# Output projection of a two-layer hybrid decoder trunk on eight cores: seven products of half matrices per pair of output chunks in place of eight

## The chip, the cores and the metric

One Trainium2 chip, all eight cores, each with its own slice of the batch and without traffic between cores. The metric is device time in microseconds of the slowest core.

## What is computed

Each of two layers normalises its input, projects it, runs three token mixers on parts of the columns, projects the concatenated mixer outputs back and adds the result to the residual stream. A gated feed-forward block with its own normalisation follows.

```python
mix = jnp.concatenate([y_pool, y_sconv, y_cconv], axis=-1)           # (B, T, D_MODEL)
x = x + jnp.einsum('btd,de->bte', mix, w_out.astype(mix.dtype))
h2 = rmsnorm(x, norm2_g)
up = jnp.einsum('btd,df->btf', h2, w_up.astype(h2.dtype))            # (B, T, 2*D_FF)
```

D_MODEL is 2048 and each core works on W = 1170 token columns, so `mix` is 16 slots of 128 features by 1170 columns in bf16, and the output projection has 16 output chunks of 128 features. Residual tiles `x` are 128 by 1170 in fp32.

## The kernel before

Every engine runs a program of its own in the order written, and semaphores join them. `pe_done`, `dve_done` and `act_done` are running counts of TensorE, VectorE and ScalarE, and `wait_ge(*dve_done.at(key))` waits until VectorE has got as far as the instruction that bears the key, with all that stands ahead of it. A name such as `("ev", "O", l, dc)` is the residual add of output chunk `dc` in layer `l`.

**The output projection ("O").** TensorE takes chunk after chunk: 16 mixer slots times three column blocks of 390, 48 matmuls into one of two three-bank PSUM tiles (L850). VectorE adds the tile to the residual tile in place (`x_add`, L1167). ScalarE squares the new tile into `E[dc % 2]` and writes the scaled copy `hB[:, dc, :]` in bf16 (`x_done`, L903 and L905), which is the input of the up-projection. VectorE sums the squares of the chunk before into `tb1` (`square_add`, L1179, key `n`). As `E` has two halves, ScalarE waits for the sum of the chunk two back before it squares again:

```python
if c > 2:
    act.wait_ge(*dve_done.at("n", norm, c - 2))
act.activation(out=(total if c == 0 else E[c % 2])[:, 0:n], in_=x[:, 0:n], func=AF.Square)
```

**Around it.** The last mixer tile of a layer, slot 11, is written by VectorE (L1404) when the projection has just started. After the projection come eight plain up-projection products of 48 matmuls (`proj` with key `U`, L672). The first of them waits before each of its 16 steps for `("h", norm, k)`, ScalarE's copy of chunk k. After it stand the norm sums (L702).

**The feed-forward stage** already multiplies by Strassen's identity in the Winograd form: per unit seven products P1 to P7 of eight steps and two matmuls of 293 columns each (L734), with weight sums on VectorE (`weight_sums`, L1204 to L1213), partial results copied out of PSUM by ScalarE (`quarter`, L969: `s1` after P1, `u2` after P6, `v` after P5) and quarters joined by VectorE (L1229, L1235, L1241). The order on TensorE is P1 of this unit, P3 and P4 of the one before, then P7, P6, P2, P5.

**Weights and residual tiles.** POOL's queue loads weights in order into a ring of 11 halves of 8 blocks (L608); an output pair (two chunks) takes four halves. SP's queue loads residual tiles and stores them after the add.

## Time and profile before

| | |
|---|---|
| median of 3 runs | 2932.1 us (2926.4 to 2935.9) |
| the profiled execution's own time | 2932.9 us |
| its span on the slowest core, core 7 | 2931.3 us |
| spans of the eight cores | 2920.2 to 2931.3 us |
| mean granted TensorE clock | 0.995 to 0.998 of 2.4 GHz |
| TensorE matmul busy, share of span | 98% |
| VectorE, ScalarE busy, share of span | 60%, 31% |

The span runs from the first to the last instruction of core 7. Durations of matmuls overlap their successors, so the pitch of a stream of them is read from a stretch's length divided by its count. Views name lines of the kernel: L850 is the output projection.

### The profile page before, as it was taken

What the parts mean: (1) busy time and instruction counts of PE and PEld (TensorE: products, weight loads), DVE (VectorE), ACT (ScalarE), POOL (GpSimd) and SP (SyncE); (2) the same over time, 40 slices, a digit from 0 to 9 for tenths busy, and PEclk for the clock granted to TensorE, in tenths of its full rate; (3) what the DMA queues carried; (4) which work ended last, traced back from release to release, by engine and by line L of the source; (5) the groups of instructions that cost most, each with busy time, mean ns of one, the idle gap of its engine ahead of it and who ended that gap; (6) DMA issues with size and microseconds to landing.
All of it is one profiled execution on the core that took longest, in us unless ns stands there. A gap on an engine that the chain in (4) does not pass through costs nothing.

```text
span 2931.3 us, 53157 instructions; the slowest of 8 cores (2920.2 to 2931.3 us)
## 1 busy us (share of the span) xinstructions
PE 2865.8 (98%) x20078; PEld 1877.1 (64%) x20078; DVE 1763.8 (60%) x1967; ACT 905.1 (31%) x1418; POOL 552.3 (19%) x646
## 2 busy tenths in 40 slices
PE   5999999999999999999999999999999999999998
PEld 2555555677765577765555555557777557777555
DVE  4886435588854488852258663357887447888213
ACT  4112132354521145531121202225444114454003
POOL 1111111222212122211111111122222112222110
PEclk9999999999999999999999999999999999999999
DMA  9988799978979977879898788998888998876863
GB/s 213 133 137 90 117 176 133 122 77 81 116 140 212 145 77 77 110 98 167 152 135 139 103 104 166 141 147 86 78 78 126 198 204 94 79 77 75 166 122 131
DMA packets 689915, 368.09 MB, mean 126 GB/s; under 512 B 522864, under 2 KB 653040, under 8 KB 688368
## 3 DMA queue, kind: packets, MB, share of 16 engines
q0 software_dynamic: 630304, 191.14, 68.1%
q1 hardware_dynamic: 49712, 162.23, 19.5%
q10 hardware_dynamic: 9648, 11.30, 1.6%
q8 instruction: 165, 2.70, 0.4%
q14 instruction: 86, 0.70, 0.1%
HBM read 468.03 MB, written 74.53 MB: 185 GB/s over the span
## 4 chain that ended last, share of the span: by engine, by line
PE 89%; DVE 4%; DMA 3%; issue 3%; ACT 1%; SPq 0%; DVEq 0%; POOL 0%; ACTq 0%; POOLq 0%
PE ps L734 38%; PE ps L794 22%; PE ps L672 19%; PE ps L850 9%; DMA sb_wr<-w_down 1%; DVE sb_mix L1285 1%; DMA sb_hR<-xT 1%; PE ps L892 1%; DMA sb_wr<-w_in 1%; DVE sb_ar L1355 0%; DVE sb_ar L1362 0%; DVE sb_tapv L1270 0%; DVE sb_mix L1463 0%; PE ps L885 0%; DVE sb_ar L1157 0%
## 5 line engine op out<-in xcount | busy, mean ns | idle before, releaser
L734 PE MATMUL ps<-sb_big,sb_ws 128*128 128x293 bf16 x5120 | 690.9, 289 | 0.0
L1157 DVE SCALAR_TENSOR_TENSOR sb_ar<-sb_ar,sb_vecs 128x1040 f32<-128x1040 f32 (+1 forms) x752 | 570.9, 821 | 51.5 <-ACT sb_ar L963 35.7
L734 PEld LDWEIGHTS ps<-sb_big,sb_ws 128*128 128x128 bf16 x5120 | 501.0, 98 | 151.4
L672 PE MATMUL ps<-sb_big,sb_wr 128*128 128x390 bf16 (+6 forms) x3168 | 536.3, 330 | 12.3 <-DVE sb_ar L1364 4.9
L794 PE MATMUL ps<-sb_mix,sb_wr 128*128 128x390 bf16 x3072 | 525.5, 329 | 8.8 <-DMA sb_wr<-w_down 3.5
L734 PE MATMUL ps<-sb_big,sb_wr 128*128 128x293 bf16 x3840 | 527.6, 289 | 1.4 <-ACT sb_ar L1096 1.4
L608 POOL DMA_DIRECT2D sb_wr<-w_up x336 | 298.0, 891 | 984.5 <-PE ps L734 752.8
L672 PEld LDWEIGHTS ps<-sb_big,sb_wr 128*128 128x128 bf16 x3168 | 303.6, 98 | 242.6 <-issue 19.3
L734 PEld LDWEIGHTS ps<-sb_big,sb_wr 128*128 128x128 bf16 x3840 | 375.7, 98 | 115.0 <-issue 1.8
L794 PEld LDWEIGHTS ps<-sb_mix,sb_wr 128*128 128x128 bf16 x3072 | 299.5, 98 | 224.3 <-issue 13.0
L963 ACT ACTIVATE sb_ar<-sb_ar,sb_vecs 128x1040 f32<-128x1040 f32 (+1 forms) x188 | 218.5, 1162 | 405.1 <-DVE sb_ar L1455 206.6
L1167 DVE TENSOR_TENSOR sb_hR<-ps,sb_hR 128x1170 f32<-128x1170 f32 x56 | 77.0, 1377 | 357.5 <-PE ps L794 306.5
L969 ACT ACTIVATE sb_ar<-ps 128x586 f32<-128x586 f32 x240 | 158.4, 660 | 390.2 <-PE ps L734 297.7
L850 PE MATMUL ps<-sb_mix,sb_wr 128*128 128x390 bf16 x1536 | 255.9, 328 | 0.0
L608 POOL DMA_DIRECT2D sb_wr<-w_down x168 | 124.5, 742 | 540.9 <-PE ps L794 406.5
L850 PEld LDWEIGHTS ps<-sb_mix,sb_wr 128*128 128x128 bf16 x1536 | 149.2, 97 | 106.4
L1167 DVE TENSOR_TENSOR sb_big<-ps,sb_big 128x1170 f32<-128x1170 f32 x38 | 52.2, 1377 | 240.8 <-PE ps L850 127.8
L608 POOL DMA_DIRECT2D sb_wr<-w_in x68 | 78.4, 1153 | 523.9 <-PE ps L672 433.7
L794 PE MATMUL ps<-sb_hR,sb_wr 128*128 128x390 bf16 x960 | 172.5, 330 | 3.5 <-DMA sb_wr<-w_down 1.6
L794 PEld LDWEIGHTS ps<-sb_hR,sb_wr 128*128 128x128 bf16 x960 | 93.9, 98 | 72.3 <-issue 6.9
L1241 DVE TENSOR_TENSOR sb_ar<-ps,sb_ar 128x586 f32<-128x586 f32 x80 | 61.5, 768 | 120.5 <-PE ps L734 120.5
L672 PE MATMUL ps<-sb_hR,sb_wr 128*128 128x390 bf16 x768 | 128.9, 328 | 0.0
(106 smaller groups left out, 1991.1 us busy)
## 6 DMA issues: line engine op xcount, KB each, us to landing
sb_wr<-w_up POOLq DMA_DIRECT2D x320, 256.0 KB, 6.4
sb_wr<-w_down POOLq DMA_DIRECT2D x168, 256.0 KB, 7.5
sb_wr<-w_in POOLq DMA_DIRECT2D x68, 512.0 KB, 8.3
xres<-sb_hR SPq DMA_DIRECT2D x56, 585.0 KB, 7.8
sb_hR<-xres SPq DMA_DIRECT2D x52, 585.0 KB, 9.4
sb_wr<-w_out POOLq DMA_DIRECT2D x64, 256.0 KB, 8.0
sb_big<-xres SPq DMA_DIRECT2D x26, 585.0 KB, 7.7
xres<-sb_big SPq DMA_DIRECT2D x24, 585.0 KB, 7.7
```

The lines of the kernel that those rows point to most:

```text
L608: pool.dma_start(out=dst, in_=src).then_inc(*w_in[half].hit(*key))
L672: ins = pe.matmul(ps[:, p0:p0 + n], lhsT=wr[:, half * 8 + k, :], rhs=src[:, k, c0:c0 + n], start=(k == 0), stop=(k == 15))
L734: ins = pe.matmul(ps[:, p0:p0 + HC // 2], lhsT=lhsT[:, k, :], rhs=rhs[:, k, c0:c0 + HC // 2], start=start and k == 0, stop=k == 7, skip_gr ...
L794: ins = pe.matmul(ps[:, p0:p0 + m], lhsT=w, rhs=act_slot(f0 + k)[:, c0:c0 + m], start=(n == 0), stop=(n == nf - 1))
L850: ins = pe.matmul(ps[:, p0:p0 + n], lhsT=w, rhs=slot(kslot[k])[:, c0:c0 + n], start=(j == 0), stop=(j == 15))
L892: ins = pe.matmul(ps[0:n, db * 512:db * 512 + 512], lhsT=act_slot(F_ROW + k)[:, c0:c0 + n], rhs=wrow[:, k, db * 512:db * 512 + 512], start ...
L963: act.activation(out=dst[:, lo:NK], in_=ext[:, e0:e0 + NK - lo], func=AF.Copy, scale=V((wname, 0), ci)).then_inc(*act_done.hit("t0", kind, ...
L969: act.activation(out=by2(dst), in_=two(ps), func=AF.Copy).then_inc(*act_done.hit(name, l, f))
L1157: v.scalar_tensor_tensor(out=d, in0=ext[:, at[t]:at[t] + dn], scalar=V((wname, t), ci), in1=d, op0=MUL, op1=ADD).then_inc(*dve_done.hit("c ...
L1167: v.tensor_tensor(out=by3(x), in0=spread(tile_of[key], W), in1=by3(x), op=ADD).then_inc(*dve_done.hit("ev", *key))
L1241: v.tensor_tensor(out=by2(E[1][:, 0:HC]), in0=two(pair(pairs_of(part, f)[1])), in1=by2(u2), op=ADD).then_inc(*dve_done.hit("C21", l, f))
L1285: v.tensor_tensor(out=prod, in0=windows(E[i % 2], VS + t0 * 16, n), in1=tap_weights(i, t0, n), op=MUL).then_inc(*dve_done.hit())
```

## The change

Output chunks 0 and 1 are computed as before. For each of the other seven pairs (two chunks: 256 output features) TensorE runs seven products of the halves. The mixer input is split into the slots 0 to 7 and 8 to 15 and into the lower 586 and the upper 586 of the 1170 columns (they overlap by two, which the adds leave out). VectorE prepares four differences of those parts once per layer (`mixed`: M3, M1, M2, M4, 32 subtractions of 128 by 586) in the place where the projection's input lay, and four weight sums per pair (`out_sums`). ScalarE copies `s1`, `u2` and `v` out of PSUM, three copies per pair. The residual add of a chunk, one instruction of 1170 columns before, becomes adds of 586, 584, 293 and 291 columns straight onto the residual tile (`out_c11`, `out_c22`, `out_last`). Residual tiles from chunk 4 on now share six places in turn instead of lying in a ring of 14, so that tile dc+5 is loaded when tile dc-1 has been stored and its copy made. Products P3 and P4 of the last pair go into the middle of the first up-projection product.

```diff
+            k = 16 * HC + (dc - 4) % 6 * W
+            return bigF[:, k:k + W]
...
+                freed = ("O", l, 1) if pr == 0 else ("P6" if c < 2 else "P4", "O", l, pr)
+                loads.append((("O", l, pr, c), w_wide(w_out_d, l, c * 4, 4, pr), 8, freed))
...
+    def out_pairs(pr):
+        return (3, 2, 1) if pr % 2 else (0, 1, 2)
...
                 if phase[0] == "O":
-                    if dc + 11 < 16:
-                        x_load(phase, dc + 11)
+                    if 4 < dc < 11:
+                        sp.wait_ge(*x_out[dc - 1].last())
+                        sp.wait_ge(*act_done.at("h", norm, dc - 1))
+                        x_load(phase, dc + 5)
...
+        def out_first(l, pr):
+            c, _, _ = out_pairs(pr)
+            out_landed(l, pr, 0)
+            claim((2 * c, 2 * c + 1), (dve_done, ("ev", "O", l, 2 * pr)))
+            out_product("P1", l, pr, pair(c), ow(l, pr, 0, 0), lower, True)
+        def out_middle(l, pr):
+            c, p7, p2 = out_pairs(pr)
+            pe.wait_ge(*dve_done.at("S3", "O", l, pr))
+            claim((2 * p7, 2 * p7 + 1), (dve_done, ("ev", "O", l, 2 * pr + 1)))
+            out_product("P7", l, pr, pair(p7), lambda k: summed(S3)[:, k, :], lambda k: M3[:, k, :], True)
+            pe.wait_ge(*dve_done.at("S2", "O", l, pr))
+            pe.wait_ge(*act_done.at("s1", "O", l, pr))
+            out_product("P6", l, pr, pair(c), lambda k: summed(S2)[:, k, :], lambda k: M2[:, k, :], False)
+            out_landed(l, pr, 1)
+            claim((2 * p2, 2 * p2 + 1), (dve_done, ("C11", "O", l, pr)))
+            out_product("P2", l, pr, pair(p2), ow(l, pr, 0, 1), lambda k: lower(8 + k), True)
+            pe.wait_ge(*act_done.at("u2", "O", l, pr))
+            out_product("P5", l, pr, pair(c), lambda k: summed(S1)[:, k, :], lambda k: M1[:, k, :], False)
+        def out_late(l, pr):
+            c, p7, _ = out_pairs(pr)
+            pe.wait_ge(*dve_done.at("S4", "O", l, pr))
+            pe.wait_ge(*act_done.at("v", "O", l, pr))
+            out_product("P3", l, pr, pair(c), lambda k: summed(S4)[:, k, :], lambda k: upper(8 + k), False)
+            pe.wait_ge(*dve_done.at("C22", "O", l, pr))
+            out_product("P4", l, pr, pair(p7), ow(l, pr, 1, 1), lambda k: M4[:, k, :], False)
...
+            for dc in range(2):
...
+            out_first(l, 1)
+            pe.wait_ge(*dve_done.at("M", l))
+            out_middle(l, 1)
+            for pr in range(2, 8):
+                out_first(l, pr)
+                out_late(l, pr - 1)
+                out_middle(l, pr)
+            turn["tile"] += turn["tile"] % 2
             for f in PLAIN:
                 for side in range(2):
                     first = f == PLAIN[0] and side == 0
-                    proj(("U", l, f, side), LO, ("h", 2 * l + 1) if first else None)
+                    proj(("U", l, f, side), LO, ("h", 2 * l + 1) if first else None, (lambda: out_late(l, 7)) if first else None)
...
+            def out_quarter(name, product, freed, pr, dst):
+                act.wait_ge(*pe_done.at(product, "O", l, pr))
+                if pr > 1:
+                    act.wait_ge(*dve_done.at(*freed))
+                act.activation(out=by2(dst), in_=two(pair(out_pairs(pr)[0])), func=AF.Copy).then_inc(*act_done.hit(name, "O", l, pr))
+            for pr in range(8):
+                n = pr + 1
+                if 0 < pr < 7:
+                    out_quarter("s1", "P1", ("C11", "O", l, pr), n, s1)
+                out_x(2 * pr)
+                if 0 < pr < 7:
+                    out_quarter("u2", "P6", ("ev", "O", l, 2 * pr + 1), n, u2)
+                out_x(2 * pr + 1)
+                if 0 < pr < 7:
+                    out_quarter("v", "P5", ("Cv", "O", l, pr), n, vv)
+                if pr == 0:
+                    act.wait_ge(*dve_done.at("M", l))
+                    out_quarter("s1", "P1", None, 1, s1)
+                    out_quarter("u2", "P6", None, 1, u2)
+                    out_quarter("v", "P5", None, 1, vv)
...
+            def mixed():
+                js = (2, 3, 4, 5, 6, 7, 1, 0)
+                for name, dst, a, b in (("M3", M3, lambda j: upper(8 + j), upper), ("M1", M1, upper, lower),
+                                        ("M2", M2, lambda j: upper(8 + j), lambda j: M1[:, j, :]),
+                                        ("M", M4, lambda j: lower(8 + j), lambda j: M2[:, j, :])):
...
+                        v.tensor_tensor(out=dst[:, j, :], in0=a(j), in1=b(j), op=SUB).then_inc(*dve_done.hit(name, l))
...
+            def add_lower(x, src, *key):
+                v.wait_ge(*dve_done.last())
+                v.tensor_tensor(out=by2(x[:, 0:HC]), in0=src, in1=by2(x[:, 0:HC]), op=ADD).then_inc(*dve_done.hit(*key))
+            def add_upper(x, ps, *key):
+                v.wait_ge(*dve_done.last())
+                for c0, c1, p0 in ((2, HC // 2, 2), (HC // 2, HC, 512)):
+                    d = x[:, W - HC + c0:W - HC + c1]
+                    v.tensor_tensor(out=d, in0=ps[:, p0:p0 + c1 - c0], in1=d, op=ADD).then_inc(*dve_done.hit(*key))
+            def out_c11(pr):
+                x = x_tile(("O", l), 2 * pr)
+                v.wait_ge(*x_in[2 * pr].at("O", l))
+                v.wait_ge(*act_done.at("s1", "O", l, pr))
+                add_lower(x, by2(s1), "s1", "O", l, pr)
+                v.wait_ge(*pe_done.at("P2", "O", l, pr))
+                add_lower(x, two(pair(out_pairs(pr)[2])), "C11", "O", l, pr)
+            def out_c22(pr):
+                x = x_tile(("O", l), 2 * pr + 1)
+                v.wait_ge(*x_in[2 * pr + 1].at("O", l))
+                v.wait_ge(*pe_done.at("P7", "O", l, pr))
+                add_upper(x, pair(out_pairs(pr)[1]), "C22", "O", l, pr)
+                v.wait_ge(*act_done.at("v", "O", l, pr))
+                v.wait_ge(*dve_done.last())
+                v.tensor_tensor(out=x[:, HC:W], in0=vv[:, 2 * HC - W:HC], in1=x[:, HC:W], op=ADD).then_inc(*dve_done.hit("Cv", "O", l, pr))
+            def out_last(pr):
+                x = x_tile(("O", l), 2 * pr + 1)
+                v.wait_ge(*act_done.at("u2", "O", l, pr))
+                add_lower(x, by2(u2), "u2", "O", l, pr)
+                v.wait_ge(*pe_done.at("P3", "O", l, pr))
+                add_upper(x_tile(("O", l), 2 * pr), pair(out_pairs(pr)[0]), "ev", "O", l, 2 * pr)
+                v.wait_ge(*pe_done.at("P4", "O", l, pr))
+                add_lower(x, two(pair(out_pairs(pr)[1])), "ev", "O", l, 2 * pr + 1)
+            norm = 2 * l + 1
+            mixed()
+            out_sums(1)
+            for dc in range(2):
+                x_add(("O", l), dc)
+            out_c11(1)
+            out_c22(1)
+            out_sums(2)
+            for pr in range(1, 8):
+                out_last(pr)
+                if pr < 7:
+                    out_c11(pr + 1)
+                for dc in (2 * pr - 2, 2 * pr - 1):
+                    if dc > 0:
+                        square_add(norm, dc, tb1[:, 0:W])
+                if pr < 7:
+                    out_c22(pr + 1)
+                if pr < 6:
+                    out_sums(pr + 2)
+            for dc in (14, 15):
+                square_add(norm, dc, tb1[:, 0:W])
```

The last loop above stands behind `mixed()`, `out_sums(1)`, `x_add` of chunks 0 and 1, `out_c11(1)`, `out_c22(1)` and `out_sums(2)`. `out_x(dc)` on ScalarE waits for `("ev", "O", l, dc)` and calls `x_done`, which is unchanged.

ScalarE's program in layer 0, before, chunks 4 to 6: a square (L903) and a copy (L905) per chunk.

```order
L903 ACTIVATE sb_ar<-sb_big 128x1170 [waits vector_done]
L905 ACTIVATE sb_hR<-sb_big,sb_vecs 128x1170
L903 ACTIVATE sb_ar<-sb_big 128x1170 [waits vector_done]
L905 ACTIVATE sb_hR<-sb_big,sb_vecs 128x1170
L903 ACTIVATE sb_ar<-sb_big 128x1170 [waits vector_done]
```

The same engine in the changed kernel, from `s1` of pair 3 to `v` of pair 3 (L1162 is `out_quarter`: the first is `s1`, the second `u2`, the third, into sb_tapv, is `v`; L972 and L974 are the square and the copy of chunks 4 and 5).

```order
L1162 ACTIVATE sb_ar<-ps 128x586 [waits tensor_done,vector_done]
L972 ACTIVATE sb_ar<-sb_big 128x1170 [waits vector_done]
L974 ACTIVATE sb_hR<-sb_big,sb_vecs 128x1170
L1162 ACTIVATE sb_ar<-ps 128x586 [waits tensor_done,vector_done]
L972 ACTIVATE sb_ar<-sb_big 128x1170 [waits vector_done]
L974 ACTIVATE sb_hR<-sb_big,sb_vecs 128x1170
L1162 ACTIVATE sb_tapv<-ps 128x586 [waits tensor_done,vector_done]
```

The copy `u2` of pair 3 now stands behind the square and the copy of chunk 4.

VectorE's program before, chunks 4 to 6: residual add (L1167) and square sum (L1179) in turn.

```order
L1167 TENSOR_TENSOR sb_big<-ps,sb_big 128x1170 [waits tensor_done,x_landed4]
L1179 TENSOR_TENSOR sb_ar<-sb_ar 128x1170 [waits scalar_done,vector_done]
L1167 TENSOR_TENSOR sb_big<-ps,sb_big 128x1170 [waits tensor_done,x_landed5]
L1179 TENSOR_TENSOR sb_ar<-sb_ar 128x1170 [waits scalar_done,vector_done]
L1167 TENSOR_TENSOR sb_big<-ps,sb_big 128x1170 [waits tensor_done,x_landed6]
```

And in the changed kernel from `out_last(2)` (four rows) through `out_c11(3)` (two rows), the two square sums of chunks 2 and 3 (L1270) and `out_c22(3)`.

```order
L1551 TENSOR_TENSOR sb_big<-sb_ar,sb_big 128x586 [waits scalar_done,vector_done]
L1558 TENSOR_TENSOR sb_big<-ps,sb_big 128x291 [waits tensor_done,vector_done]
L1558 TENSOR_TENSOR sb_big<-ps,sb_big 128x293
L1551 TENSOR_TENSOR sb_big<-ps,sb_big 128x586 [waits tensor_done,vector_done]
L1551 TENSOR_TENSOR sb_big<-sb_ar,sb_big 128x586 [waits x_landed6,scalar_done,vector_done]
L1551 TENSOR_TENSOR sb_big<-ps,sb_big 128x586 [waits tensor_done,vector_done]
L1270 TENSOR_TENSOR sb_ar<-sb_ar 128x1170 [waits scalar_done,vector_done] x2
L1558 TENSOR_TENSOR sb_big<-ps,sb_big 128x291 [waits x_landed7,tensor_done,vector_done]
L1558 TENSOR_TENSOR sb_big<-ps,sb_big 128x293
L1575 TENSOR_TENSOR sb_big<-sb_tapv,sb_big 128x584 [waits scalar_done,vector_done]
```

The square sums of chunks 2 and 3 have moved behind the sixth row, which waits for product P2 of pair 3.

## Rows read from the trace of the kernel before

**Rows 1.** The chain that ended last, merged: start, length (us), what.

```profile
59.10 10.36 PE ps L672 x48
...
81.49 8.29 PE ps L672 x48
...
347.50 127.78 PE ps L850 x768
475.28 8.02 PE ps L672 x48
...
541.35 271.12 PE ps L734 x2128
```

**Rows 2.** Core 7, the page's costliest groups: busy us, mean ns, idle before.

```profile
L850 PE MATMUL ps<-sb_mix,sb_wr 128*128 128x390 bf16 x1536 | 255.9, 328 | 0.0
```

**Rows 3.** Core 7, VectorE in order of time, around the projection's first chunk.

```profile
331.12 1.38 DVE L1376 TENSOR_TENSOR sb_ar<-ps,sb_R 128x1173 f32<-128x1173 f32 x1 [0.22 <-DVE sb_mix L1335]
332.60 1.38 DVE L1378 TENSOR_TENSOR sb_ar<-sb_ar,sb_R 128x1173 f32<-128x1173 f32 x1
...
347.61 1.38 DVE L1404 TENSOR_TENSOR sb_mix<-ps,sb_ar 128x1170 bf16<-128x1170 f32 x1 [1.15 <-PE ps L672]
```

**Rows 4.** Core 7, all engines in order of time, the last chunk and behind it.

```profile
475.12 8.18 PE L672 MATMUL ps<-sb_hR,sb_wr 128*128 128x390 bf16 x48
475.46 1.38 DVE L1167 TENSOR_TENSOR sb_big<-ps,sb_big 128x1170 f32<-128x1170 f32 x1 [5.33 <-PE ps L850]
476.75 1.37 DVE L1179 TENSOR_TENSOR sb_ar<-sb_ar 128x1170 f32<-128x1170 f32 x1
476.99 1.18 ACT L903 ACTIVATE sb_ar<-sb_big 128x1170 f32<-128x1170 f32 x1 [5.59 <-DVE sb_big L1167]
478.07 1.26 ACT L905 ACTIVATE sb_hR<-sb_big,sb_vecs 128x1170 bf16<-128x1170 f32 x1
```

**Rows 5.** Core 7, feed-forward stage's first product, ScalarE and TensorE in order of time.

```profile
540.06 1.15 ACT L1096 ACTIVATE sb_ar<-ps 128x1170 f32<-128x1170 f32 x1 [6.87 <-PE ps L672]
541.35 2.20 PE L734 MATMUL ps<-sb_big,sb_wr 128*128 128x293 bf16 x16 [1.44 <-ACT sb_ar L1096]
543.64 0.66 ACT L969 ACTIVATE sb_ar<-ps 128x586 f32<-128x586 f32 x1 [2.44 <-PE ps L734]
```

**Rows 6.** Core 7, VectorE, the weight sums of one feed-forward unit.

```profile
610.72 0.68 DVE L1204 TENSOR_TENSOR sb_ws<-sb_wr 128x1024 bf16<-128x1024 bf16 x1
611.32 0.69 DVE L1205 TENSOR_TENSOR sb_ws<-sb_wr 128x1024 bf16<-128x1024 bf16 x1
```

**Rows 7.** Groups by shape: fp32 add of 586, bf16 of 2344 and 1024 columns.

```profile
L1229 DVE TENSOR_TENSOR sb_ar<-ps,sb_ar 128x586 f32<-128x586 f32 x80 | 61.5, 769 | 73.0 <-PE ps L734 43.1 <-DVE sb_ar L1157 29.1 <-ACT sb_ar L1001 0.4
L1205 DVE TENSOR_TENSOR sb_ws<-sb_wr 128x1024 bf16<-128x1024 bf16 x80 | 54.8, 685 | 0.0
L1192 DVE TENSOR_TENSOR sb_big<-sb_big 128x2344 bf16<-128x2344 bf16 x16 | 22.1, 1379 | 1.7
```

**Rows 8.** Core 7, TensorE in order of time, two waits and what followed.

```profile
59.10 13.10 PE L672 MATMUL ps<-sb_big,sb_wr 128*128 128x400 bf16 x64 [4.90 <-DVE sb_ar L1348]
...
958.66 4.06 PE L794 MATMUL ps<-sb_mix,sb_wr 128*128 128x390 bf16 x12 [3.45 <-DMA sb_wr<-w_down]
964.35 1.13 PE L794 MATMUL ps<-sb_hR,sb_wr 128*128 128x390 bf16 x3 [1.62 <-DMA sb_wr<-w_down]
```

**Rows 9.** Core 7, busy time by stretch; the third number from the right is the granted clock.

```profile
59.10:69.50 10.40, 10.40 (x49) 5.44 (x50) 2.92 (x3) 2.42 (x2) 0.00 (x0) 0.80 1.43 176
541.00:812.00 271.00, 270.65 (x2126) 208.06 (x2127) 218.75 (x293) 132.14 (x242) 65.22 (x76) 1.00 0.90 93
958.60:968.00 9.40, 7.71 (x24) 3.38 (x25) 0.00 (x0) 0.00 (x0) 0.00 (x0) 0.51 0.99 135
1479.00:1600.00 121.00, 117.83 (x1073) 68.10 (x1074) 93.00 (x66) 25.53 (x29) 14.25 (x13) 1.00 0.95 138
```

**Rows 10.** Who TensorE waited for on core 7: total us, times, longest.

```profile
PE ps L672 <- DVE sb_ar L1364: 4.9, 10, 1.3
PE ps L672 <- DVE sb_ar L1348: 4.9, 1, 4.9
PE ps L794 <- DVE sb_hR L1167: 3.9, 3, 1.3
```

**Rows 11.** DMA issues: line, count, KB each, median us from issue to landing.

```profile
xres<-sb_hR SPq DMA_DIRECT2D x56, 585.0 KB, 7.8
sb_hR<-xres SPq DMA_DIRECT2D x52, 585.0 KB, 9.4
sb_wr<-w_out POOLq DMA_DIRECT2D x64, 256.0 KB, 8.0
```

More of the change, by code:

```diff
@@ L419, in pairs_of, with lower, upper @@
         return (3, 2, 1) if (UPS[part][-1] - f) % 2 == 0 else (0, 1, 2)
+    def out_pairs(pr):
+        return (3, 2, 1) if pr % 2 else (0, 1, 2)
+    def lower(k):
+        return slot(kslot[k])[:, 0:HC]
+    def upper(k):
+        return slot(kslot[k])[:, W - HC:W]
     def worked_before(f):
@@ L534, in _ @@
                         sp.wait_ge(*x_out[dc].last())
-                for dc in range(2 * i, min(2 * i + 2, 9)):
+                for dc in (0, 1, 2, 3, 5, 6, 7, 8, 9)[2 * i:2 * i + 2]:
                     x_load(("O", l), dc)
@@ L541, in _ @@
             sp.wait_ge(*pe_done.at("B", l, 5))
-            for dc in (9, 10):
-                x_load(("O", l), dc)
+            x_load(("O", l), 4)
             if l < LAST:
@@ L776, in late_products, with out_product @@
             product("P4", l, f, pair(p7), wq(l, f, 1, 1), T4, False)
+        def out_product(name, l, pr, ps, lhsT, rhs, start):
+            for k in range(8):
+                for p0, c0 in ((0, 0), (512, HC // 2)):
+                    ins = pe.matmul(ps[:, p0:p0 + HC // 2], lhsT=lhsT(k), rhs=rhs(k)[:, c0:c0 + HC // 2],
+                                    start=start and k == 0, stop=k == 7,
+                                    skip_group_check=not start)
+            ins.then_inc(*pe_done.hit(name, "O", l, pr))
@@ new lines, in out_landed, with ow @@
+        def out_landed(l, pr, kh):
+            for c in (2 * kh, 2 * kh + 1):
+                key = ("O", l, pr, c)
+                pe.wait_ge(*w_in[place[key][0]].at(*key))
+        def ow(l, pr, side, kh):
+            return lambda k: wide(place[("O", l, pr, 2 * kh + k // 4)][0])[:, k % 4, side * 128:side * 128 + 128]
+        def out_first(l, pr):
[3 more added lines that the diff above has]
+            out_product("P1", l, pr, pair(c), ow(l, pr, 0, 0), lower, True)
@@ L837, in _ @@
             mix_gate[10] = (act_done, ("cn", l, 5))
-            for dc in range(16):
+            for dc in range(2):
                 key = ("O", l, dc)
@@ L1082, in _, with out_x @@
                     act.wait_ge(*x_out[dc].at("D", l - 1, 1))
-            for dc in range(16):
+            def out_x(dc):
                 act.wait_ge(*dve_done.at("ev", "O", l, dc))
@@ L1181, in normalised @@
         def normalised(l):
-            for dst, k0, c0, stored in ((B11, 0, 0, range(4, 12)), (B21, 8, 0, (12, 13)), (B22, 8, W - HC, (14, 15)), (T1, 0, W - HC, ())):
-                for dc in stored:
-                    v.wait_ge(*x_out[dc].at("O", l))
+            for dst, k0, c0 in ((B11, 0, 0), (B21, 8, 0), (B22, 8, W - HC), (T1, 0, W - HC)):
                 for k in range(0, 8, 2):
@@ L1419, in _ @@
                     v.wait_ge(*ps_out.at(l, g))
-            for dc in range(16):
-                x_add(("O", l), dc, 2 * l + 1)
+            def mixed():
[4 more added lines that the diff above has]
+                    v.wait_ge(*dve_done.last())
+                    for j in js:
+                        if name == "M3" and j == 2:
+                            v.wait_ge(*act_done.at("cn", l, 5))
+                            v.wait_ge(*act_done.at("Q", l, 2))
+                            v.wait_ge(*act_done.at("Q", l, 3))
+                        if name == "M3" and j < 2:
+                            v.wait_ge(*act_done.at("Q", l, j))
+                        v.tensor_tensor(out=dst[:, j, :], in0=a(j), in1=b(j), op=SUB).then_inc(*dve_done.hit(name, l))
@@ new lines, in out_sums @@
+            def out_sums(pr):
+                for c in range(4):
+                    v.wait_ge(*w_in[place[("O", l, pr, c)][0]].at("O", l, pr, c))
+                if pr > 1:
+                    v.wait_ge(*pe_done.at("P5", "O", l, pr - 1))
+                w = [[[wide(place[("O", l, pr, 2 * kh + g)][0])[:, :, side * 128:side * 128 + 128] for g in range(2)] for kh in range(2)] for side in range(2)]
+                s = [[x[:, g * 512:g * 512 + 512].rearrange("p (a b) -> p a b", a=4) for g in range(2)] for x in (S1, S2, S3, S4)]
+                for g in range(2):
+                    v.tensor_tensor(out=s[0][g], in0=w[1][0][g], in1=w[1][1][g], op=ADD).then_inc(*dve_done.hit("S1", "O", l, pr))
+                for g in range(2):
+                    v.tensor_tensor(out=s[2][g], in0=w[0][0][g], in1=w[1][0][g], op=SUB).then_inc(*dve_done.hit("S3", "O", l, pr))
+                v.wait_ge(*dve_done.at("S1", "O", l, pr))
+                for g in range(2):
+                    v.tensor_tensor(out=s[1][g], in0=s[0][g], in1=w[0][0][g], op=SUB).then_inc(*dve_done.hit("S2", "O", l, pr))
+                if pr > 1:
+                    v.wait_ge(*pe_done.at("P3", "O", l, pr - 1))
+                v.wait_ge(*dve_done.at("S2", "O", l, pr))
+                for g in range(2):
+                    v.tensor_tensor(out=s[3][g], in0=w[0][1][g], in1=s[1][g], op=SUB).then_inc(*dve_done.hit("S4", "O", l, pr))
```

7 lines of the change are left out of this document (4 added, 3 removed).

## The prediction

> **What bounds the kernel now.** The chain that ended last comes first. Its pieces inside the output projection are TensorE alone: 768 matmuls from 347.50 us in 127.78 us, then the first up-projection product with no gap [rows 1]. The page's group of these matmuls has no idle time before it in either layer [rows 2]. So the stage is bound by the number of matmul columns, and a change there is worth what TensorE sheds minus the waits that it gains. The order of time around the last chunk shows how the other engines follow: residual add, square, scaled copy and square sum each take 1.2 to 1.4 us and are done well within the 8 us of the next product [rows 4]. The waits of TensorE elsewhere are short, most of 1.3 us, with one of 4.9 us [rows 10]; the granted clock of the feed-forward stage and of a stretch with the 1.3 us waits is 1.00 [rows 9].
>
> **What is removed.** A pair of chunks takes 96 matmuls of 390 columns now. Their pitch is 127.78 / 768 = 166.4 ns, so 15.97 us. It will take 7 x 16 = 112 matmuls of 293 columns. The feed-forward stage runs that very shape at 271.12 / 2128 = 127.4 ns [rows 1], so 14.27 us. Seven pairs save 7 x 1.70 = **11.9 us per layer**. The Trainium skill ("TensorE: Matmul & The Clock Gate", section "Wait — 56ns, not 53.3ns?") gives a warm pitch of columns over 2.4 GHz plus about 2.5 ns; that would be 165.0 and 124.6 ns, and an estimated 13.2 us per layer saved. Both shapes are in the trace, and the sum goes by them.
>
> **What is added, at the start of the stage** (times from the projection's first matmul at 347.3). VectorE writes the last mixer tile until 1.7 us [rows 3], then makes the 32 subtractions of 586 bf16 columns. That shape is not in the trace. 2344 columns take 1.379 us and 1024 take 0.685, so 0.53 ns per column [rows 7], and 586 take 0.45; an independent successor starts 0.08 before the end (0.60 from 610.72 to 611.32 for a length of 0.68 [rows 6]), so 0.37 each. With four waits on its own last result, each about 0.18 more (a dependent one starts 0.10 after the end, 331.12 + 1.38 to 332.60 [rows 3]), they end at 14.2. The 512-column weight sums take 0.33 each, eight of them 2.8 with waits: 17.0. Only then come the residual adds of chunks 0 and 1, which end at 18.4 and 19.7. TensorE, through pair 0 and P1 at 18.0, needs the first of them for its PSUM banks: a wait of 0.5. ScalarE has square and copy of both chunks ahead of `s1`: 4 activations, 2 x (1.08 + 1.16) = 4.5 [rows 4], from 18.55 on, then 0.66 for `s1` [rows 5]. TensorE starts P6 at about 23.85 (0.14 after ScalarE's end, 541.21 to 541.35 [rows 5]) though P7 ended at 20.6: a wait of **3.2**.
>
> **What is added, in every later pair.** This is the term that decides. ScalarE may square chunk 4 only when VectorE has summed the squares of chunk 2. Before, that sum followed at once on the next residual add. Now the sums of chunks 2 and 3 stand behind `out_c11(3)`, whose second add waits for P2 of pair 3. On ScalarE the copy `u2` of pair 3 stands behind chunk 4's square and scaled copy. And the product right after P2 on TensorE is P5, which waits for `u2`. So nothing of this path lies beside TensorE's work:
>
> - P2's last matmul to VectorE: 0.34 (next product at 475.12, add at 475.46 [rows 4])
> - the add of 586 columns: 0.77 [rows 7]
> - gap 0.10 and the square sum 1.37 [rows 3, 4]
> - to ScalarE 0.15, square 1.08 to the next start, copy 1.16 [rows 4]
> - `u2` 0.66, to TensorE 0.14 [rows 5]
>
> Together **5.8 us**, in which TensorE stands. It holds for pairs 3 to 7: 5 x 5.77 = 28.9. In pair 2 the sum of chunk 1 is late in the same way, but what waits is `v`, wanted by P3 after P5 and P1 (4.1 us): 1.7. In the last pair the sums of chunks 12 and 13 stand behind P4; the path from there to the copy of chunk 14 is 0.34 + 0.77 + 0.10 + 1.37 + 0.15 + 1.08 + 1.26 + 0.14 = 5.2, of which 18 matmuls (3.0) cover a part: 2.2, and chunk 15's copy, 2.24 after that against 0.5 of work, gives 1.7 more.
>
> Waits per layer: 0.5 + 3.2 + 1.7 + 28.9 + 3.9 = 38.2 against 11.9 saved, so **+26.3**.
>
> **The clock.** After the 4.9 us wait the first 48 matmuls took 10.36 us, the same count later 8.29 [rows 1, 8], and the granted clock was 0.80 in that stretch [rows 9]: 2.1 us lost, TensorE at 1.2 instead of 2.4 GHz for about 4 us after standing. After waits of 3.45 and 1.62 us, 9.4 us ran at 0.51 [rows 9]; of these TensorE worked 7.7, so 3.8 were lost. Waits of about 1.3 us left it at 1.00 [rows 9]. A 5.6 us gap after every 14.3 us of work is nearest to the 4.9 us one: 5 x 2.1 = 10.5. For the 3.2 us wait I take 1, for the two at the end 1: **12.5 per layer**, with bounds of 0 and 5 x 3.8 = 19 for the five. The skill's page (section "HAM oscillation — how this bites in real kernels") describes a loop whose waits let the clock fall each time, so that every round starts at the low one. By that rule all five gaps pay; the two rows bear it out.
>
> **What costs nothing.** VectorE's work per pair is 8 x 0.33 of weight sums, 5 adds of 0.77, 2 split adds of 0.9 and 2 square sums of 1.37, about 11 us of a period near 20. A weight load is issued early by a ring of 11 halves, with at least one pair (14 us) between the product that frees a half and the weight sum that wants it, and lands in 8.0 us. Tile 10 is loaded when tile 4 is stored (7.8) and copied, and lands 9.4 later [rows 11], about 20 us ahead of its add. If one of these were late the wait would fall on VectorE, and its price is bounded by 9.4 us once. Behind the stage nothing changes place relative to the up-projection.
>
> **Sum.** 2 x (26.3 + 12.5) = 77.6 on the profiled 2932.9 gives 3010.5; that execution is 0.8 above the median, so **3010 us**.
>
> **The rivals.**
> - *The clock holds.* The low clock would need longer idling than 5.6 us. For: only the short waits of 1.3 us, after which it held. Against: both long waits. Time: 2932.1 + 52.6 = 2985. Chance 0.12.
> - *VectorE is slow.* The 586-column subtractions and the sums over strided weight blocks run at the fp32 rate, 0.77 long [rows 7], 0.68 apart. Then the preparation ends 10 us later and every pair's sums take 2.8 more; TensorE waits 12 more per layer: 3034. The feed-forward sums of the same type speak against it. Chance 0.08.
> - *Faster, because the path does not close.* If VectorE had the sums of the chunks before done while it waits for P2, that is if ScalarE's count was already reached, the 28.9, the 1.7 and their clock would vanish. Left are 0.5 + 3.2 + 3.9 + 0.6 of small waits against 11.9: -3.7 per layer, and with 2 of clock 2929. It decides where the sums are 5.8 us earlier. The printed order of both engines says they are not. Chance 0.03.
> - *The forecast above*, 0.77.
>
> **Range.** From the clock's lower bound, 2985, less 5 for the waits' own error, to the slow VectorE, 3034: 2980 to 3036. The upper clock bound, 3010 + 17, lies inside. A difference of 0.3% (9 us) is about what can be told from none. Faster 0.03, within 0.3% 0.01, slower 0.96.
>
> **What the changed profile would show.** Right: matmuls of 293 columns at a pitch of 127 ns; in pairs 3 to 7 of each layer a TensorE gap of about 5.6 us before P5, released by ScalarE's PSUM copy, that copy right behind a square and a scaled copy, and these right behind VectorE's square sum; a gap of 3.2 before P6 of pair 1; a granted clock of 0.8 to 0.9 over the stage and 1.00 outside it; the stage with its first up-projection product 135.8 + 39 = 175 us long. The prediction is wrong if the gaps before P5 are absent or under 4 us, if the clock stays at 1.00, or if TensorE waits for VectorE's weight sums.

## The result, and the profile after

| kernel | median (us) | runs |
|---|---|---|
| before | 2928.9 (2926.2 to 2935.9) | 6 |
| after | 3005.5 (2997.0 to 3007.0) | 5 |

The changed kernel takes **1.0252 times** the time of the kernel before, 95% interval [1.0234, 1.027]: slower by 2.5%. The forecast was 3010 us, 78 us above the base of that time, 2932.1 us; measured are 76.6 us between the two medians. In some executions of every kernel, the kernel before included, the cores of a die ran at a lower granted clock and the time was some per cent longer (3483 us once for after): these are left out of every median and ratio here, while the 2936, 2935.6 and 2913 us in the texts on record below are medians that include them, of e5_all, e1_sums_ahead and e7_u_gate.

The page is now of core 0. First, whom TensorE waited for (total us, times, longest us):

```profile
core 0 of [0, 1, 2, 3, 4, 5, 6, 7], span 3001.3 us
...
PE ps L795 <- ACT sb_ar L1162: 59.8, 12, 5.6
...
PE ps L685 <- ACT sb_hR L974: 6.8, 4, 1.8
...
PE ps L685 <- DVE sb_ar L1439: 4.9, 1, 4.9
...
PE ps L795 <- ACT sb_tapv L1162: 2.6, 2, 1.3
```

L795 is the projection's new product, L1162 the copy out of PSUM (`out_quarter`), L685 the projections in and up, L974 the scaled copy of a finished chunk. The 4.9 us wait is the old one of [rows 10]; the other three rows are new. 59.8 us in 12 waits is the main term in one row: ten of 5.35 to 5.6 us and two of 3.0.

What leads to one of the ten, pair 4 of layer 0, all engines in order of time (start, length, what, in brackets the idle time before and its releaser):

```profile
422.83 2.18 PE L795 MATMUL ps<-sb_mix,sb_wr 128*128 128x293 bf16 x16
...
425.19 0.77 DVE L1551 TENSOR_TENSOR sb_big<-ps,sb_big 128x586 f32<-128x586 f32 x1 [3.82 <-PE ps L795]
425.88 2.85 DVE L1270 TENSOR_TENSOR sb_ar<-sb_ar 128x1170 f32<-128x1170 f32 x2
427.34 1.18 ACT L972 ACTIVATE sb_ar<-sb_big 128x1170 f32<-128x1170 f32 x1 [11.66 <-DVE sb_ar L1270]
428.42 1.25 ACT L974 ACTIVATE sb_hR<-sb_big,sb_vecs 128x1170 bf16<-128x1170 f32 x1
...
429.58 0.64 ACT L1162 ACTIVATE sb_ar<-ps 128x586 f32<-128x586 f32 x1
...
430.37 4.08 PE L795 MATMUL ps<-sb_big,sb_ws 128*128 128x293 bf16 x16 [5.35 <-ACT sb_ar L1162]
434.24 3.10 PE L795 MATMUL ps<-sb_mix,sb_wr 128*128 128x293 bf16 x16
```

P2 ends, VectorE makes C11's second add, only then the two square sums that ScalarE has stood 11.66 us for; ScalarE squares, copies, and only then makes `u2`. TensorE stands for 5.35 us, and the 16 matmuls behind it take 4.08 us where the 16 before took 2.18. The clock over stretches of this stage (third number from the right):

```profile
344.20:517.30 173.10, 137.70 (x933) 95.42 (x933) 94.26 (x169) 49.59 (x53) 22.89 (x29) 0.90 0.97 130
...
429.30:436.20 6.90, 5.83 (x25) 3.63 (x26) 1.13 (x3) 3.81 (x5) 0.00 (x0) 0.51 1.14 162
436.20:446.00 9.80, 9.80 (x79) 7.55 (x78) 5.91 (x13) 0.66 (x1) 1.48 (x2) 1.00 0.63 125
```

P5 behind the other four waits of the layer, and what follows the last (24 matmuls of 390 columns, such a block took 4.16 us from 340.28, before any of the waits):

```profile
409.21 3.63 PE L795 MATMUL ps<-sb_big,sb_ws 128*128 128x293 bf16 x16 [5.35 <-ACT sb_ar L1162]
...
452.84 3.99 PE L795 MATMUL ps<-sb_big,sb_ws 128*128 128x293 bf16 x16 [5.35 <-ACT sb_ar L1162]
...
474.36 3.49 PE L795 MATMUL ps<-sb_big,sb_ws 128*128 128x293 bf16 x16 [5.35 <-ACT sb_ar L1162]
...
495.38 4.08 PE L795 MATMUL ps<-sb_big,sb_ws 128*128 128x293 bf16 x16 [5.35 <-ACT sb_ar L1162]
499.25 5.01 PE L685 MATMUL ps<-sb_hR,sb_wr 128*128 128x390 bf16 x24
```

The other waits of the stage, TensorE in order of time, the start of it and then its end:

```profile
363.19 2.20 PE L795 MATMUL ps<-sb_big,sb_ws 128*128 128x293 bf16 x16 [0.76 <-DVE sb_hR L1258]
368.39 3.57 PE L795 MATMUL ps<-sb_big,sb_ws 128*128 128x293 bf16 x16 [3.00 <-ACT sb_ar L1162]
...
393.54 2.19 PE L795 MATMUL ps<-sb_mix,sb_ws 128*128 128x293 bf16 x16 [1.29 <-ACT sb_tapv L1162]
...
513.13 0.66 PE L685 MATMUL ps<-sb_hR,sb_wr 128*128 128x390 bf16 x3 [1.81 <-ACT sb_hR L974]
515.36 1.13 PE L685 MATMUL ps<-sb_hR,sb_wr 128*128 128x390 bf16 x3 [1.57 <-ACT sb_hR L974]
```

And the preparation on VectorE, the rows that answer to [rows 3, 7] (subtractions of 586 bf16 columns, then two of the eight weight sums):

```profile
346.23 6.28 DVE L1526 TENSOR_TENSOR sb_big<-sb_mix 128x586 bf16<-128x586 bf16 x16 [0.31 <-DVE sb_mix L1495]
352.61 6.27 DVE L1526 TENSOR_TENSOR sb_big<-sb_mix,sb_big 128x586 bf16<-128x586 bf16 x16
358.80 0.75 DVE L1537 TENSOR_TENSOR sb_ws<-sb_wr 128x512 bf16<-128x512 bf16 x2
```

### The profile page after: what moved, and what is told of

It is laid out like the page before. It is cut to its first block, busy times and chain, and to the rows that moved or that the text cites. A ratio compares the mean times of both kernels' runs of the same rounds, so it can differ in the third digit from the quotient of the medians.

```text
span 3001.3 us, 54357 instructions; the slowest of 8 cores (2988.2 to 3001.3 us)
## 1 busy us (share of the span) xinstructions
PE 2865.7 (95%) x20282; PEld 1908.5 (64%) x20302; DVE 1866.9 (62%) x2241; ACT 929.6 (31%) x1460; POOL 552.1 (18%) x646
## 4 chain that ended last, share of the span: by engine, by line
PE 85%; DVE 6%; issue 4%; DMA 3%; ACT 1%; SPq 0%; DVEq 0%; POOL 0%; ACTq 0%; POOLq 0%
PE ps L747 37%; PE ps L855 21%; PE ps L685 19%; PE ps L795 7%; DMA sb_wr<-w_down 1%; DVE sb_big L1526 1%; DVE sb_mix L1376 1%; DVE sb_ar L1270 1%; PE ps L961 1%; DMA sb_hR<-xT 1%; DMA sb_wr<-w_in 1%; DVE sb_ar L1446 0%; DVE sb_ar L1453 0%; DVE sb_tapv L1361 0%; DVE sb_mix L1647 0%
## 5 line engine op out<-in xcount | busy, mean ns | idle before, releaser
L747 PE MATMUL ps<-sb_big,sb_ws 128*128 128x293 bf16 x5120 | 690.9, 289 | 0.0
L747 PEld LDWEIGHTS ps<-sb_big,sb_ws 128*128 128x128 bf16 x5120 | 501.0, 98 | 151.3
L685 PE MATMUL ps<-sb_big,sb_wr 128*128 128x390 bf16 (+6 forms) x3157 | 537.7, 331 | 12.9 <-DVE sb_ar L1455 5.3
L855 PE MATMUL ps<-sb_mix,sb_wr 128*128 128x390 bf16 x3072 | 523.5, 328 | 5.7 <-DVE sb_hR L1258 2.6
L685 PEld LDWEIGHTS ps<-sb_big,sb_wr 128*128 128x128 bf16 x3168 | 304.3, 98 | 243.7 <-issue 21.3
L855 PEld LDWEIGHTS ps<-sb_mix,sb_wr 128*128 128x128 bf16 x3072 | 299.0, 97 | 219.9 <-issue 7.7
L855 PE MATMUL ps<-sb_hR,sb_wr 128*128 128x390 bf16 x960 | 172.2, 330 | 8.0 <-DMA sb_wr<-w_down 6.2
L795 PE MATMUL ps<-sb_big,sb_ws 128*128 128x293 bf16 x672 | 108.3, 325 | 61.3 <-ACT sb_ar L1162 59.8
L855 PEld LDWEIGHTS ps<-sb_hR,sb_wr 128*128 128x128 bf16 x960 | 93.8, 98 | 76.1 <-issue 10.4
L685 PE MATMUL ps<-sb_hR,sb_wr 128*128 128x390 bf16 x768 | 134.6, 336 | 6.8 <-ACT sb_hR L974 6.8
L795 PEld LDWEIGHTS ps<-sb_big,sb_ws 128*128 128x128 bf16 x672 | 72.4, 109 | 93.5 <-issue 65.3
L685 PEld LDWEIGHTS ps<-sb_hR,sb_wr 128*128 128x128 bf16 x768 | 76.2, 100 | 63.3 <-issue 12.6
```

Source lines behind the costliest of these rows:

```text
L685: ins = pe.matmul(ps[:, p0:p0 + n], lhsT=wr[:, half * 8 + k, :], rhs=src[:, k, c0:c0 + n], start=(k == 0), stop=(k == 15))
L747: ins = pe.matmul(ps[:, p0:p0 + HC // 2], lhsT=lhsT[:, k, :], rhs=rhs[:, k, c0:c0 + HC // 2], start=start and k == 0, stop=k == 7, skip_gr ...
L795: ins = pe.matmul(ps[:, p0:p0 + HC // 2], lhsT=lhsT(k), rhs=rhs(k)[:, c0:c0 + HC // 2], start=start and k == 0, stop=k == 7, skip_group_ch ...
L855: ins = pe.matmul(ps[:, p0:p0 + m], lhsT=w, rhs=act_slot(f0 + k)[:, c0:c0 + m], start=(n == 0), stop=(n == nf - 1))
```

## The experiments

Each is an edit of the changed kernel or of an earlier experiment. The ratio is to the kernel before, run on the same chip. e3_fill and e6_x_small rest on two executions each and e10_changed_slots on three, the others on five or more.

| kernel | median (us) | ratio, 95% interval |
|---|---|---|
| after | 3005.5 | 1.0252 [1.0234, 1.027] |
| e2_u2_ahead | 2935.1 | 1.0019 [1.0006, 1.0031] |
| e1_sums_ahead | 2935.4 | 1.003 [1.0005, 1.0055] |
| e4_sums_ahead_end | 2928.2 | 0.9999 [0.9976, 1.0023] |
| e5_all | 2920.1 | 0.9978 [0.9941, 1.0014] |
| e3_fill | 2979.1 | 1.0178 [1.0154, 1.0203] |
| e6_x_small | 2903.5 | 0.992 [0.989, 0.995] |
| e7_u_gate | 2911.9 | 0.9958 [0.9932, 0.9984] |
| e8_slots_gate | 2905.4 | 0.9931 [0.9888, 0.9975] |
| e9_slots | 2905.0 | 0.9915 [0.9893, 0.9937] |
| e10_changed_slots | 2999.2 | 1.0245 [1.0218, 1.0271] |
| e11_sums_slots | 2924.3 | 0.9994 [0.9975, 1.0012] |

### The path through two engines, cut on either

On VectorE, the square sums of the pair before go ahead of `out_c11`:

```diff
                 out_last(pr)
-                if pr < 7:
-                    out_c11(pr + 1)
                 for dc in (2 * pr - 2, 2 * pr - 1):
                     if dc > 0:
                         square_add(norm, dc, tb1[:, 0:W])
                 if pr < 7:
+                    out_c11(pr + 1)
                     out_c22(pr + 1)
```

> One edit to the changed kernel: VectorE's two square sums per pair stand ahead of out_c11 of the next pair instead of behind it. Theory (the path P2, add, square sum, square, copy, u2, P5 holds TensorE up): the five waits of 5.35 us per layer before P5 and the one of 1.3 before P3 of pair 2 vanish with their share of the clock; left are 0.8 and 3.0 at the start and 1.8 and 1.6 at the end, against 11.9 saved, so 2 to 4 us per layer below the kernel before: 2921 to 2926, ratio 0.998. Rival (VectorE and ScalarE have simply too much to do per pair, the order only moves the wait): TensorE waits elsewhere for about as long, 2990 or more. Rival (the price is the clock alone): falls by no more than 20 us, 2985.

On ScalarE alone, `u2` goes ahead of the square:

```diff
-                out_x(2 * pr)
                 if 0 < pr < 7:
                     out_quarter("u2", "P6", ("ev", "O", l, 2 * pr + 1), n, u2)
-                out_x(2 * pr + 1)
+                out_x(2 * pr)
                 if 0 < pr < 7:
                     out_quarter("v", "P5", ("Cv", "O", l, pr), n, vv)
+                out_x(2 * pr + 1)
```

> One edit to the changed kernel, on ScalarE alone: copy u2 of a pair stands ahead of the square and scaled copy of chunk 2pr, and copy v between the two chunks. VectorE keeps its late square sums. Theory: the sum is as late as before, but what stands behind it is v, which P3 wants 4.1 us later than P5 wants u2; so no wait before P5, and 1.3 to 1.6 us before P3 of pairs 2 to 6, a clock of 1.00 there: about 3 us per layer over the kernel before, 2935. Rival (VectorE's lateness itself holds TensorE up, through its adds or banks): the waits before P5 stay, 3000. Rival (load of ScalarE): no gain over 10 us.

Both remove all ten waits of 5.35 us and the time falls by 65 to 68 us by the ratios, though each touches a different engine and takes no work from it. So the wait was the closed path, and the rivals of too much work on an engine fall. The second leaves a shorter one in its place, four times a layer, in pairs 3 to 6 where the text on record had 2 to 6 (TensorE's waits, core 4):

```profile
PE ps L795 <- ACT sb_tapv L1162: 10.3, 8, 1.3
...
PE ps L685 <- ACT sb_hR L974: 6.8, 4, 1.8
PE ps L795 <- ACT sb_ar L1162: 6.0, 2, 3.0
```

It was measured where expected. The first should have been 10 to 14 us faster than that and was not. The waits of its slowest core, 5, for the projection's products, and what VectorE waited for there from 400 to 480 us:

```profile
PE ps L795 <- ACT sb_ar L1162: 8.3, 4, 3.0
PE ps L795 <- DVE sb_ws L1539: 6.9, 2, 5.7
```

```profile
DVE sb_ws L1537 <- DMA sb_wr<-w_out: 12.2, 2, 8.3
```

A new releaser: the weight sums, which wait for output weights that have not landed.

### The waits at the end and at the start of the stage

```diff
# on top of e1_sums_ahead
             for pr in range(1, 8):
-                out_last(pr)
+                if pr < 7:
+                    out_last(pr)
...
                     out_c22(pr + 1)
+                else:
+                    out_last(pr)
...
```

> The edit of the first kernel, and in the last pair the sums of chunks 12 and 13 stand ahead of out_last(7). Theory: the two waits in the first up-projection product (1.8 and 1.6 us) shrink to 0.4, so 3 us per layer below the first kernel, and 1 us per layer of low clock with them: 2914 to 2919. Rival (these two waits are for the copies themselves, which need the last adds): no change against the first kernel.

```diff
# on top of that; in mixed(), ahead of the last eight subtractions
+                    if name == "M":
+                        x_add(("O", l), 0)
...
-            for dc in range(2):
-                x_add(("O", l), dc)
+            x_add(("O", l), 1)
# and on ScalarE, ahead of chunk 1's square and no longer behind it
+                if pr == 0:
+                    act.wait_ge(*dve_done.at("M", l))
+                    out_quarter("s1", "P1", None, 1, s1)
```

> The edits of the kernel above, and at the start of the stage VectorE adds chunk 0 before the last eight of its 32 subtractions and ScalarE copies s1 of pair 1 between chunks 0 and 1. Theory: the waits of 0.8 and 3.0 us before P7 and P6 of pair 1 vanish, with up to 1 us of low clock; 4 to 5 us per layer below the kernel above: 2906 to 2911, ratio 0.993, near the full 11.9 us per layer saved. Rival (the subtractions themselves are what P6 waits for): the 3.0 us stay and the time is that of the kernel above.

The waits that each was to remove are gone from the records, but for 0.4 us at the end. Neither reached its expected time, and the intervals of e1_sums_ahead, e4_sums_ahead_end and e5_all overlap one after the other, so the time alone doesn't show what either edit is worth: single executions of e5_all ran from 2909 to 2948 us. In the profiled one, core 0 waited for up-projection weights and core 4 for weight sums (TensorE's waits):

```profile
PE ps L685 <- DMA sb_wr<-w_up: 5.3, 1, 5.3
```

```profile
PE ps L795 <- DVE sb_ws L1542: 6.9, 1, 6.9
```

Behind both stand transfers again, as VectorE's weight sums wait for weights. That opened a second question. (Core 0 took 2945.5 us at a mean clock of 0.985, more than its waits for weights add up to; what else slowed it I haven't separated.)

### The clock, priced alone

```diff
# ahead of P5
+            if pr > 2:
+                other = 0 if pr % 2 else 3
+                claim((2 * other,), (dve_done, ("ev", "O", l, 2 * pr - 2)))
+                for k in range(40):
+                    pe.matmul(pair(other)[:, 0:HC // 2], lhsT=ow(l, pr, 0, 1)(k % 8), rhs=lower(8 + k % 8)[:, 0:HC // 2],
+                              start=True, stop=True)
```

> The changed kernel with 40 more matmuls of 293 columns ahead of P5 of the pairs 3 to 7 in both layers. They write the idle pair of PSUM banks with a result that nothing reads, so the output is the same, and they need 40 x 127.4 ns = 5.1 us, nearly all of the 5.35 us that the engine stood still there. Theory (the idle time is one price, and the half clock after it a second one): the wait is as long as before, since the chain through the other engines is the same, but the granted clock stays at 1.00 after it; two of the changed kernel's phases of 3.4 and 6.8 us at half clock cost 1.7 and 3.4 us each, about 2.1 to 2.6 us for each of ten gaps, so the time is 3005.5 - 21 to 26 = 2980 to 2985 us. Rival 1 (the clock falls there for another reason, such as the whole chip's load): the clock falls in the same places and the time stays at 3005 us. Rival 2 (the fill makes P5 later, since 40 matmuls at the end of the phase take longer than the gap): above 3005 us.

The filler and P5 behind it (TensorE in order of time, core 2), then the stretch that holds the five waits with its clock, here and in the changed kernel (core 0):

```profile
427.84 5.16 PE L831 MATMUL ps<-sb_mix,sb_wr 128*128 128x293 bf16 x40
433.35 2.20 PE L795 MATMUL ps<-sb_big,sb_ws 128*128 128x293 bf16 x16 [0.35 <-ACT sb_ar L1168]
```

```profile
405.00:500.00 95.00, 93.24 (x726) 70.31 (x725) 49.76 (x84) 31.50 (x34) 11.26 (x13) 1.00 0.88 154
```

```profile
405.00:500.00 95.00, 69.39 (x467) 49.54 (x468) 47.06 (x80) 31.23 (x34) 9.75 (x11) 0.86 1.03 139
```

P5 starts as long after P2 as before, 7.54 us from start to start (425.81 to 433.35 here, 422.83 to 430.37 in the changed kernel), but takes 2.20 us instead of 4.08. The ratio falls from 1.0252 to 1.0178, 22 us by the middles, 9 to 34 by the ends of the two intervals: the clock is a price of its own, and it goes with TensorE's standing, since 40 more matmuls in each gap kept it at 1.00.

### Why the weights came late

Transfers from 420 to 435 us, where the last pair's output weights are issued: core 5 of before, then the same in e5_all (count, KB each, median us to landing; the rows ahead that begin with q are queues with their share of the DMA engines):

```profile
q0 software_dynamic: 1876, 0.93, 58.3%
q1 hardware_dynamic: 288, 1.20, 21.4%
...
sb_wr<-w_out POOLq DMA_DIRECT2D x4, 256.0 KB, 10.7
```

```profile
q1 hardware_dynamic: 583, 2.42, 60.3%
...
sb_big<-xT SPq DMA_DIRECT2D x2, 585.0 KB, 10.0
sb_wr<-w_out POOLq DMA_DIRECT2D x3, 256.0 KB, 18.9
```

The change had cut the room for x tiles from 14 slots to 10, so that tiles 10 to 15 are loaded in the middle of the stage, each when a tile has been stored. Two cuts on top of e5_all:

```diff
+            n = 64 if phase[0] == "O" and dc > 9 else W
+            sp.dma_start(out=x_tile(phase, dc)[:, 0:n], in_=src[:, 0:n])...
```

> The kernel with all four waits gone (expected 2906 to 2911, measured 2936), with one more edit: the loads of x tiles of chunks 10 to 15 bring only 64 of 1170 columns, so the residual of these chunks is wrong in the output; this leaves 6 x 0.56 MB out of the transfers of each output projection. Theory A (the output weights are late at 435 to 465 us because the x tiles are loaded among the stores now that there are ten slots): the output weights of the last pairs land in 10 to 14 us instead of 18 to 24, the waits of 5 to 7 us for the last pair's weight sums are gone on every core, and the slowest core comes to 2905 to 2915 us. Theory B (they are late because the loads of up-projection weights start early and crowd them out): landing stays over 18 us, the waits stay, and the time is 2930 to 2940 us.

```diff
+            if kind == "U" and (i, key[3]) == (PLAIN[0], 0):
+                pool.wait_ge(*pe_done.at("P6", "O", l, 6))
```

> The kernel with all four waits gone, with one more edit: the queue that issues the weights waits, ahead of the first up-projection weights, for product P6 of pair 6, which comes about 11 us after the room is free. Theory B (the early loads of up-projection weights crowd out the output weights of the last pair): these land in 10 to 14 us, their waits go, and the time falls to 2905 to 2920 us, unless the up-projection weights are then late themselves. Theory A (the x tiles are the cause; the last output weights are issued 10 us ahead of the first up-projection weights and are late already in a window in which no up-projection weight is under way): the waits for output weights stay, and the later start of the up-projection weights adds a wait at the first up-projection product, 2935 to 2950 us.

With the loads cut to 32 KB (e6_x_small) the output weights land in 8.2 us on the same core, TensorE waits for no weight sum in the stage on any core, and all spans of the profiled execution lie between 2891.8 and 2897.5 us:

```profile
sb_wr<-w_out POOLq DMA_DIRECT2D x3, 256.0 KB, 8.2
sb_big<-xT SPq DMA_DIRECT2D x2, 32.0 KB, 6.6
```

The gate alone left them at 19.0 us there, against the 10 to 14 that its theory named. Its time lies in the range of theory B and not in that of theory A, but its interval overlaps that of e5_all, so the time shows nothing for either. The landings and the first cut speak for theory A. The last cut keeps the computation whole: tiles 10 and 11 go into the room of tiles 1 and 0, before the crowded stretch, and 12 to 15 follow 4 to 7.

```diff
-            if dc < 4:
-                return hRF[:, 8 * T - (dc + 1) * W:8 * T - dc * W]
-            k = 16 * HC + (dc - 4) % 6 * W
+            a = 11 - dc if dc in (10, 11) else dc
+            if a < 4:
+                return hRF[:, 8 * T - (a + 1) * W:8 * T - a * W]
+            k = 16 * HC + (dc - 4) % 8 * W
...
-                    if 4 < dc < 11:
+                    if dc in (1, 2) or 4 < dc < 9:
...
-                        x_load(phase, dc + 5)
+                        x_load(phase, 12 - dc if dc < 3 else dc + 7)
...
```

> The kernel with the four waits gone and the gate ahead of the first up-projection weights (2913 us), with one more edit: x tiles 10 and 11 are loaded after chunks 0 and 1 into the room that these leave, and 12 to 15 after chunks 4 to 7, so that only one load instead of three falls behind pair 4. The computation is the reference's. Theory A (loads of x tiles among the stores make the weights late): the weights of up-projection that are issued behind 446 us land in 15 to 20 us instead of 25, one to two of the waits of 2 to 4 us go on each core, and the time is 2902 to 2910 us, between the kernel with the gate and the one whose late x tiles were left out (2906 us in the median of its fast runs, spans 2892 to 2898). Theory B (any transfer costs wherever it stands, since the sum of bytes in the stage is too large): 2911 to 2918 us.

> The same order of x tile loads, without the gate ahead of the up-projection weights. If the gate is worth something by itself, this is 5 to 15 us above the kernel that has both (2910 to 2922 us); if what the gate gave was only the scatter between runs of the kernel with the four waits gone (2936 us in its median, 2909 to 2948 in single runs), the two agree within 3 us.

Both come to 2905 us, with the gate (e8_slots_gate) and without (e9_slots), so no gain of the gate is seen once the loads are moved. (The 2906 us in the first of the two texts is e6_x_small, 2903.5 in the table.) The output weights land in 14.8 us on core 5 of e9_slots, not in 8.2 and not in 18.9, and TensorE waits for weights in neither projection on any core. So where the loads stand costs, and not their bytes alone. e9_slots is **0.9915 [0.9893, 0.9937]** of the kernel before, faster than the kernel before and the changed one. In its chain the whole projection is TensorE without a gap, from pair 0 to the first up-projection product (start, length, what; core 2):

```profile
344.31 15.97 PE ps L912 x96
360.28 95.70 PE ps L796 x752
455.98 4.00 PE ps L686 x24
```

The one wait left stands in the first up-projection product, in order of time:

```profile
467.99 0.66 PE L686 MATMUL ps<-sb_hR,sb_wr 128*128 128x390 bf16 x3 [0.44 <-ACT sb_hR L975]
```

### Does the account close?

The new load order alone on the changed kernel, and on e1_sums_ahead:

> The changed kernel itself with the new order of x tile loads alone (10 and 11 after chunks 0 and 1, 12 to 15 after chunks 4 to 7). Theory: in the changed kernel nothing waits for a transfer in the stage, since a pair takes 20 us, so the gaps of 5.35 us and the half clock stay as they are and the time is 3003 to 3007 us. Rival (the late x tiles already cost in the changed kernel, for example by making the copies of chunks 14 and 15 late): 2990 to 3000 us.

> Of the four order waits only the one of 5.35 us is gone (the square sums of a pair ahead of the next C11), together with the new order of x tile loads. If the account of terms is whole, that edit is worth what was first expected of it, about 80 us of the changed kernel's 3005.5: 2921 to 2926 us, against 2935.6 measured without the new order of loads. If something else than late weights took the missing 10 to 14 us, it stays at 2931 to 2936 us.

On the changed kernel the time lies in the rival's range, but the ratio is 1.0245 against 1.0252, and the two intervals leave room for anything from a gain of 15 us to a loss of 11. So the time alone doesn't decide between the two. TensorE's wait does not change (core 0):

```profile
PE ps L796 <- ACT sb_ar L1165: 59.5, 12, 5.4
```

On e1_sums_ahead the same lines brought 2935.4 to 2924.3, into the range first expected of that edit. In the first layer's projection TensorE waited 1.5 to 6.9 us for weight sums on six cores of e1_sums_ahead and 0.3 to 4.6 us on three of e11_sums_slots. So late weights were the missing term as far as the profiles show; by the times alone it is close, as the two intervals just overlap (1.0005 to 1.0055 and 0.9975 to 1.0012). From the changed kernel to this one the ratio falls from 1.0252 to 0.9994, 76 us (65 to 86 by the ends of the intervals), against a predicted 2 x (28.9 + 1.7 + 10.5) = 82 for the waits before P5 and P3 and their clock. The waits at the start and at the end of the stage, with their clock, come to about 2 x (7.1 + 1.9) = 18 by the rows of the changed kernel; from 0.9994 to e9_slots' 0.9915 are 23 us (11 to 35).

## Why the prediction was right, point by point

- **Saved.** Right. The stage without gaps (e9_slots) is 0.85% faster, 25 us (18 to 31), against 2 x 11.9 = 23.8. In its chain 752 matmuls take 95.70 us, a pitch of 127.3 ns, and the stage with its first up-projection product lasts from 344.3 to 468.6 us, 124.3 against 135.8 before: 11.5 us saved with a wait of 0.44 still in it.
- **The path before P5.** Right in mechanism, place and number of times. Five waits of 5.35 us a layer; the visible wait was put at 5.6. (Sixteen matmuls have a record of 2.20 us at a pitch that gives 2.04. So a wait in the records is 0.16 shorter than what TensorE loses by it, and the sum's 5.77 answers to 5.51.) Most of the difference is one step: the square sum does not read the add ahead of it and starts 0.69 us after that add does (425.19 to 425.88), not 0.77 + 0.10.
- **The other waits.** P7 0.76 (0.5), P6 3.00 (3.2), P3 1.29 (1.7), the end 1.81 + 1.57 (2.2 + 1.7). Together 0.76 + 3.00 + 1.29 + 26.75 + 3.38 = 35.2 a layer in the records, about 36.8 with 0.16 for each of the ten, against 38.2: somewhat too much, above all before P5.
- **The clock.** From the projection's first matmul to the end of the first up-projection product is 516.5 - 344.3 = 172.2 us, 36.4 more than before (predicted 39). The rows of layer 0 on core 0 give the clock's share: P5 takes 3.63, 4.08, 3.99, 3.49 and 4.08 us instead of 2.20, and what follows the second and the fifth 0.9 and 0.8 more, 10.0 in all (10.5 predicted); P6 of pair 1 takes 3.57, 1.4 more (1 predicted), and the last row 1.13 instead of 0.66, 0.5 more (1 predicted). That is 11.9 against 12.5. With 36.8 of waits and 11.9 saved the stretch should be 36.8 longer, and 36.4 is measured. So both terms were a little large, and two layers of it are 72.8 us where 77.6 was predicted. The medians' 76.6 lies nearer to the forecast than the stages do, but the ratio's interval, 69 to 79 us, holds both, so that nearness shows nothing. Mean clock 0.90, as said. After each of the ten waits before P5 on core 0 its 16 matmuls take 3.5 to 4.1 us instead of 2.20. The Trainium skill ("TensorE: Matmul & The Clock Gate", section "HAM oscillation — how this bites in real kernels") describes a loop whose waits let the clock fall, so that it pays in every round; the trace agrees, ten times of ten. e3_fill prices it at 22 us (9 to 34) against 2 x 10.5 of the prediction for these waits.
- **VectorE's preparation.** Sixteen subtractions take 6.28 us, 0.39 each (0.37 predicted); two weight sums 0.75 (pitch 0.33). The rival of slow arithmetic falls.
- **What costs nothing.** Right for the changed kernel, wrong as a statement about the stage. "At least one pair (14 us)" of slack was set against a landing of 8.0 us taken from the kernel before, and 9.4 us once was called a bound. The landing is not a constant: from 420 to 435 us it was 11.0, 13.4 and 15.7 us on cores 5, 4 and 0 of the changed kernel, and 18.9, 24.3 and 18.3 on the same cores of e5_all. And the wait did not stay on VectorE: TensorE stood up to 6.9 us for a weight sum. I had seen tile 10 moved behind a store and asked only whether the tile was late, not what it delays. The slow period hid it.
- **The rivals.** The clock did not hold; the path closed. The third rival, 2929 if the square sums were earlier, is near what e11_sums_slots is, where they are: 2924.3.
